# MLP blocks 1 to 10 of 11 computed feature-major, with the weights stationary and the 256 tokens moving

**Profiler page.** One profiled execution on the slowest core, in us unless ns is written; L12 is line 12 of the kernel. 1 busy time (PEld: TensorE's weight loads), 2 busy tenths in 40 slices (PEclk: granted clock), 3 DMA queues, 4 the chain that ended last, 5 costly groups with the idle time before them and its releaser, 6 DMA issues.

```text
span 1692.8 us, 24538 instructions
## 1 busy us (share of the span) xinstructions
PE 1670.1 (99%) x10066; PEld 1383.8 (82%) x10066; DVE 1152.0 (68%) x1835; ACT 968.3 (57%) x1522; POOL 19.9 (1%) x54
## 2 busy tenths in 40 slices
PE   9999999999999999999999999999999999999998
PEld 7778888887888888888888888888888888888886
DVE  6887875778788667555676578655575556985554
ACT  7845554577374447444667676544464456975443
POOL 1000000010000000000000000000000000000000
PEclk9999999999999999999999999999999999999999
DMA  7323355542244555455544335555555555455553
GB/s 265 125 82 132 147 183 187 178 169 107 77 168 162 180 196 188 178 195 177 210 185 153 134 124 177 218 194 190 208 192 194 181 217 187 149 187 180 193 180 143
DMA packets 41872, 291.67 MB, mean 172 GB/s; under 512 B 4673, under 2 KB 4929, under 8 KB 7713
## 3 DMA queue, kind: packets, MB, share of 16 engines
q1 hardware_dynamic: 39312, 280.68, 46.0%
q0 software_dynamic: 2304, 8.91, 1.5%
q10 hardware_dynamic: 144, 0.52, 0.1%
HBM read 289.05 MB, written 1.05 MB: 171 GB/s over the span
## 4 chain that ended last, share of the span: by engine, by line
PE 84%; DVE 10%; ACT 3%; issue 1%; DMA 1%; SPq 0%; DVEq 0%; ACTq 0%
PE pg L535 21%; PE pg L538 21%; PE pg L536 21%; PE pg L485 4%; PE pg L487 3%; PE pg L486 3%; DVE wl L2004 3%; PE ps L843 2%; PE ps L678 2%; DMA raw<-weights 1%; ACT wh L1339 1%; PE ps L892 1%; PE ps L662 1%; PE ps L964 0%; DVE hTl L2603 0%
## 5 line engine op out<-in xcount | busy, mean ns | idle before, releaser
L2004 DVE TENSOR_TENSOR wl<-raw,wh 128x1024 fp32r<-128x1024 f32 x494 | 581.3, 1220 | 183.7 <-ACT wh L1339 180.6
L535 PE MATMUL pg<-wh,hTh 128*128 128x512 f32 x1676 | 661.0, 394 | 1.3 <-ACT arena L1391 1.0
L538 PE MATMUL pg<-wh,hTl 128*128 128x512 f32 x1676 | 653.4, 390 | 0.0
L536 PE MATMUL pg<-wl,hTh 128*128 128x512 f32 x1676 | 652.5, 389 | 0.0
L1339 ACT ACTIVATE wh<-raw 128x1024 fp32r<-128x1024 f32 x522 | 522.8, 1054 | 201.7 <-DMA raw<-weights 191.4
L538 PEld LDWEIGHTS pg<-wh,hTl 128*128 128x128 f32 x1676 | 314.5, 188 | 67.0 <-DVE hTl L2070 0.3
L535 PEld LDWEIGHTS pg<-wh,hTh 128*128 128x128 f32 x1676 | 314.8, 188 | 64.0 <-ACT arena L1391 1.4
L536 PEld LDWEIGHTS pg<-wl,hTh 128*128 128x128 f32 x1676 | 315.0, 188 | 62.2
L485 PE MATMUL pg<-wh,hTh 128*128 128x512 f32 x416 | 171.4, 412 | 2.2 <-DVE wl L2004 2.2
L1445 ACT ACTIVATE arena<-pg,sm 128x256 f32<-128x256 f32 (+1 forms) x67 | 36.6, 547 | 237.4 <-PE pg L538 237.3
L487 PE MATMUL pg<-wh,hTl 128*128 128x512 f32 x416 | 163.0, 392 | 0.0
(11 more groups left out here) (406 smaller groups left out, 1322.7 us busy)
## 6 DMA issues: line engine op xcount, KB each, us to landing
raw<-weights SPq DMA_DIRECT2D x265, 1024.0 KB, 4.8
arena<-wide POOLq DMA_DIRECT2D x9, 512.0 KB, 3.7
raw<-weights SPq DMA_DIRECT2D x2, 512.0 KB, 6.4
cst<-const_tables POOLq DMA_DIRECT2D x1, 1024.0 KB, 5.3
plainh<-dist_tables POOLq DMA_DIRECT2D x2, 512.0 KB, 6.2
arena<-gate_mix POOLq DMA_DIRECT2D x1, 1024.0 KB, 8.3
x<-x_in ACTq DMA_DIRECT2D x1, 512.0 KB, 3.9
x<-x_in SPq DMA_DIRECT2D x1, 512.0 KB, 9.5
```

The source lines that it names most:

```text
L535: pe.matmul(dst, high, wh[:, slot, at], start=start, stop=False)
L536: pe.matmul(dst, high, wl[:, slot, at], start=False, stop=False)
L538: return pe.matmul(dst, low, wh[:, slot, at], start=False, stop=stop)
L2004: tt(wl[:, slot, h], raw[:, slot, h], wh[:, slot, h], ALU.subtract)\
```

**Timings so far.**

- median of 3 runs: 1694.83 us (1693.57 to 1696.85)
- span of the profiled execution: 1692.8 us
- TensorE matmuls (PE) busy: 1670.1 us, 99% of the span, 10066 matmuls
- TensorE weight loads (PEld) busy: 1383.8 us, 82%, 10066 loads
- VectorE (DVE) busy: 1152.0 us, 68%
- ScalarE (ACT) busy: 968.3 us, 57%
- chain that ended last: PE 84%, DVE 10%, ACT 3%
- DMA: 291.67 MB, mean 172 GB/s

**Computes.**

```python
def swiglu(x, w_in, w_out):
    gate, up = jnp.split(x @ w_in, 2, axis=-1)
    return (jax.nn.silu(gate) * up) @ w_out

def second_block(...):
    for layer in range(DEPTH):
        g = norm_g[layer]
        h = swiglu(rms_norm_2(x, g[0]), ffn_w_in[layer, 0], ffn_w_out[layer, 0])
        x = x + 0.5 * rms_norm_2(h, g[1])
        ...  # a mixer
        h = swiglu(rms_norm_2(x, g[4]), ffn_w_in[layer, 1], ffn_w_out[layer, 1])
        x = x + 0.5 * rms_norm_2(h, g[5])
    return x
```

**Change tried.** Blocks 1 to 10 of each MLP swap the operands: a 128x128 piece of the weights is stationary and the 256 tokens move, so a block's sums come out with features on the partitions, four 256-column regions (two gate, two up) in the two banks. The three passes of a chunk go to one region after another. A block has 96 matmuls of 256 columns instead of 48 of 512. The hidden values need no transposes then; block 0 stays as it was, with its group. The norm scale now varies along the columns: two small matmuls per MLP, in block 1, spread it over all partitions (`ROW_SCALE`). VectorE first multiplies all four regions with it, from `pg` into SBUF; ScalarE applies silu there in place; VectorE multiplies gate and up; then ScalarE takes the high part and VectorE the low part straight from SBUF, for blocks 7 to 10 after the last block. Beside what is shown, three semaphores are declared.

```diff
@@ -458,11 +458,22 @@
         FINAL_X = 4 * (DEPTH - 1) + 4 * 6
         X_AT = KF - KD
         MERGED_AT = 12
-        EARLY = range(X_AT // 2)
-        LATE = range(X_AT // 2, KF // 2)
-
-        def ff_part(hid, j):
-            return hid[:, :, FF_PART * j:FF_PART * (j + 1)]
+
+
+        FIRST_ROWS = V(0, 512).rearrange("p (m f) -> p m f", m=M)
+        EARLY = range(1, X_AT // 2)
+        LATE = range(X_AT // 2, FF_BLOCKS)
+        ROW_SCALE = V(5120, S)
+        NORMS_BEFORE_FFN = (3, 5, 6, 8)
+
+        def feature_sums(j):
+
+            return V(1024 + 1024 * (j % 2))
+
+        def feature_hidden(j):
+
+            v = V(3072 + 512 * (j - LATE[0]), 512) if j in LATE else feature_sums(j)[:, 0:512]
+            return v.rearrange("p (k s) -> p k s", k=2)
 
         GROUPS_BEFORE_HYB = DEPTH * 18 + 15 + 8
 
@@ -1000,19 +1011,58 @@
                 gemm(D, (512,) * 2, ("evac_dve",) * 2, chunk0=MERGED_AT, inside={(0, 2): merged_half(1)},
                      tail=first_tile(X_AT) if last_layer else first_tile_rest, early=None if last_layer else first_halves)
 
-            def ffn(following=None):
-                hid = V(0, 2 * FF).rearrange("p (m f) -> p m f", m=M)
-                for j in range(FF_BLOCKS):
-                    gemm(D, (512,), ("evac_dve",), chunk0=X_AT, head=j == 0)
-                    if j and j - 1 in EARLY:
-                        pe.wait_ge(sem["evac_dve"], st.evacs["evac_dve"] - 1)
-                        transpose_groups(hid, (j - 1,), 0)
-
-                def late():
-                    pe.wait_ge(sem["evac_dve"], hidden_done)
-                    transpose_groups(hid, LATE, 0)
-                hidden_done = st.evacs["evac_dve"]
-                gemm(FF, (512,) * 2, ("evac_dve",) * 2, between=late,
+            def feature_block(inside):
+
+
+                pe.wait_ge(sem[st.history[-2][0]], st.history[-2][1])
+                pair = st.block % 2
+                for u in range(2):
+                    slot = st.used % SPLIT_SLOTS
+                    for i in range(4):
+                        unit_ready(st.used, i, 512)
+                        k = 4 * u + i
+                        high, low = hTh[:, X_AT + k, :], hTl[:, X_AT + k, :]
+                        for f in range(4):
+                            at = slice(512 * i + P * f, 512 * i + P * (f + 1))
+                            last = split_product(pg[:, 2 * pair + f // 2, S * (f % 2):S * (f % 2) + S], wh[:, slot, at],
+                                                 wl[:, slot, at], high, low, k == 0 and f % 2 == 0,
+                                                 k == KD - 1 and f % 2 == 1)
+                        if i == 3:
+                            last.then_inc(sem["unit_used"], 1)
+                        if (u, i) in inside:
+                            inside[u, i]()
+                    st.used += 1
+                st.evacs["evac_dve"] += 1
+                st.history.append(("evac_dve", st.evacs["evac_dve"]))
+                st.block += 1
+
+            def ffn(number, following=None):
+                gemm(D, (512,), ("evac_dve",), chunk0=X_AT, head=True)
+                first_done = st.evacs["evac_dve"]
+
+                def row_scale():
+
+                    pe.wait_ge(sem["rs_ready"], NORMS_BEFORE_FFN[number])
+                    for m in range(M):
+                        last = pe.matmul(ps[:, bank_of(groups["made"] + 1), tile(m)], RS[:, m:m + 1].broadcast_to([P, P]),
+                                         ident, start=True, stop=True)
+                    last.then_inc(sem["rows_ready"], 1)
+
+                def first_hidden():
+
+                    pe.wait_ge(sem["evac_dve"], first_done)
+                    transpose_groups(FIRST_ROWS, (0,), 0)
+
+                for j in range(1, FF_BLOCKS):
+                    if j == 2:
+                        c.wait("rows_read")
+                    feature_block({(1, 0): row_scale, (1, 2): first_hidden} if j == 1 else {})
+                for j in range(1, FF_BLOCKS):
+                    groups["made"] += 1
+                    for ch in (2 * j, 2 * j + 1):
+                        for m in range(M):
+                            group_of[(ch, m)] = groups["made"]
+                gemm(FF, (512,) * 2, ("evac_dve",) * 2,
                      tail=(lambda n: None) if following is None else first_tile(following))
 
             def hybrid():
@@ -1316,12 +1366,12 @@
                 gdn(l)
                 retention()
                 merge_out(l)
-            ffn(following=0)
+            ffn(0, following=0)
             hybrid()
-            ffn(following=X_AT)
-            ffn(following=0)
+            ffn(1, following=X_AT)
+            ffn(2, following=0)
             recurrent()
-            ffn()
+            ffn(3)
 
 
         @block.scalar
@@ -1395,15 +1445,16 @@
 
             made = [0]
 
-            def split_groups(gs, dst, gain=None):
+            def split_groups(gs, dst, gain=None, src=None):
 
                 for g in gs:
                     bank = bank_of(made[0])
                     made[0] += 1
                     c.wait("tr_done")
                     if gain is None:
+                        v = ps[:, bank, :] if src is None else src
                         last = act.activation(hTh[:, dst + 2 * g:dst + 2 * g + 2, :],
-                                              ps[:, bank, :].rearrange("p (k s) -> p k s", k=2), ACT.Copy)
+                                              v.rearrange("p (k s) -> p k s", k=2), ACT.Copy)
                     else:
                         for j in range(2):
                             k = 2 * g + j
@@ -1757,21 +1808,38 @@
                 c.step(act.activation(E8, E8, ACT.Exp, scale=-1.0))
                 act.activation(LAM, E8, ACT.Ln, bias=1.0).then_inc(sem["lam_ready"], 1)
 
+            def feature_high(j):
+
+                c.wait("hid_ready")
+                made[0] += 1
+                act.activation(hTh[:, 2 * j:2 * j + 2, :], feature_hidden(j), ACT.Copy).then_inc(sem["tr_high"], 1)
+
             def ffn(aside=None):
-                hid = V(0, 2 * FF).rearrange("p (m f) -> p m f", m=M)
                 for j in range(FF_BLOCKS):
                     st.used += 2
                     pump(st.used + 2)
-                    act.wait_ge(sem["unit_used"], st.used)
-                    read_pair(ff_part(hid, j), 2 * (st.block % 2), ACT.Silu, FF_PART).then_inc(sem["silu_done"], 1)
+                    if j == 0:
+                        act.wait_ge(sem["unit_used"], st.used)
+                        read_pair(FIRST_ROWS, 2 * (st.block % 2), ACT.Silu, FF_PART).then_inc(sem["silu_done"], 1)
+                    else:
+                        if j == 1:
+                            c.wait("rows_ready")
+                            act.activation(ROW_SCALE, ps[:, bank_of(made[0] + 1), 0:S], ACT.Copy)\
+                               .then_inc(sem["rows_read"], 1)
+                            split_groups((0,), 0)
+                        elif j - 1 in EARLY:
+                            feature_high(j - 1)
+                        act.wait_ge(sem["evac_dve"], st.evacs["evac_dve"] + 1)
+                        gate = feature_sums(j)[:, 0:512]
+                        act.activation(gate, gate, ACT.Silu).then_inc(sem["silu_done"], 1)
                     st.evacs["evac_dve"] += 1
                     st.block += 1
-                    if j and j - 1 in EARLY:
-                        split_groups((j - 1,), 0)
                 pump(st.used + 3)
+                for j in LATE:
+                    feature_high(j)
                 if aside:
                     aside()
-                gemm_out(FF, lambda: split_groups(LATE, 0))
+                gemm_out(FF)
 
             def hybrid():
                 raw3 = V(0, 3072).rearrange("p (m f) -> p m f", m=M)
@@ -2067,8 +2135,8 @@
                     c.wait("tr_high")
                     if gain is None:
                         h = slice(dst + 2 * g, dst + 2 * g + 2)
-                        last = tt(hTl[:, h, :], ps[:, bank, :].rearrange("p (k s) -> p k s", k=2), hTh[:, h, :],
-                                  ALU.subtract)
+                        v = ps[:, bank, :] if src is None else src
+                        last = tt(hTl[:, h, :], v.rearrange("p (k s) -> p k s", k=2), hTh[:, h, :], ALU.subtract)
                     else:
                         for j in range(2):
                             k = 2 * g + j
@@ -2680,24 +2748,52 @@
                 log_sigmoid(rp("lam"))
                 c.step(ts(LAM, LAM, 8.0, None, ALU.mult))
 
+            def feature_low(j):
+
+                c.wait("tr_high")
+                made[0] += 1
+                tt(hTl[:, 2 * j:2 * j + 2, :], feature_hidden(j), hTh[:, 2 * j:2 * j + 2, :], ALU.subtract)\
+                    .then_inc(sem["tr_low"], 1)
+
+            def feature_block(j):
+
+                sums = feature_sums(j)
+                parts = sums.rearrange("p (f s) -> p f s", f=4)
```

(33 more changed lines are left out.)

**Predicted.** The prediction took gapless TensorE matmuls as the bound. Narrower matmuls +14.4 us, saved transposes -18.0 us and the row of scales 1 us summed to about -2.6 us, giving 1693 us, range 1680 to 1711.

**After the run.** The edit cost 0.53% of the run time.

| | before | after |
|---|---|---|
| median | 1694.74 us (4 runs) | 1703.72 us (4 runs, 1702.99 to 1704.4) |
| ratio | | 1.0053, 95% interval 1.0041 to 1.0065 |
| span of the profiled execution | 1692.8 us | 1701.2 us |

The forecast was 1693 us, slightly faster; the time lies inside the range given, but on the slower side.

The account below looks back on a forecast made before the run.

Parts of the forecast that it names:

- a sum of 2.6 us less than before: Whole kernel: +14.4 us for matmuls, -18.0 us for transposes, 1 us for the row of scales; about -2.6 us.
- the cost of a 256-column matmul: Changed blocks: 0.117 us per matmul, read from the small projection, so 96 make 11.26 us a block.
- The old matmul: Blocks before the change: 0.227 us per 512-column matmul, so 48 make 10.90 us a block.
- the mechanism: 40 blocks on TensorE: more, narrower matmuls cost +14.4 us, against -18.0 us for transposes that go.
- The transposes: Ten blocks in each of four MLPs: four transposes cost 0.45 us a block, so dropping them saves 18.0 us.
- The two small matmuls per MLP: Row of scales in each MLP: adds two small matmuls, an estimated 1 us in all.
- nothing else moves the end: VectorE reads two 512-column banks and ScalarE waits, but idle time and double-buffered sums keep this from the end.
- The way to the other side: Changed blocks: weight loads stretch the step to 0.122 us, a block to 11.71 us, +32.4 us; time 1710 us.

**Why the forecast missed.**

The forecast was 1693 us, from a sum of 2.6 us less than before; measured was 9.0 us more. A step is the time from one matmul's start to the next one's.

- **The main cause: the change doubles the number of matmuls in 40 blocks, and each fp32r matmul with 128 stationary columns costs 13.3 ns beside its columns.** At the full clock (granted 1.00, the 2.4 GHz level) 512 columns are 213.3 ns and took 226.7; 256 are 106.7 ns and took 120.0. So a block that took 10.88 us as 48 matmuls takes 11.52 as 96, and 40 blocks pay 25.6 us. Shown both ways: the old kernel with only the matmuls cut in two was 25.0 us slower (1719.23 against 1694.21 us), and the changed kernel with 512 columns per matmul was 25.4 us faster than with 256 (1678.35 against 1703.72 us; it left out half of the weight pieces).
- **What failed in the prediction** is the cost of a 256-column matmul: the sum took it as 0.117 us, read from a small projection elsewhere in the kernel, and it is 0.120. That is 2.7 ns, but over 3840 matmuls 10.3 us, and it turned the sign. The projection's tiles have 16 and 32 stationary columns there, where the changed blocks have 128; with the weight pieces cut to 32 columns the changed kernel itself took 0.118 us a step. So the rows that were read had the right moving operand and the wrong stationary one. The old matmul was taken as 0.2271 us and is 0.2267 (+0.8 us over the blocks).
- **Right: the mechanism and the other terms.** The added matmuls against the saved transposes were the whole matter. The transposes were put at 18.0 us, and are 18.2 by the traces (4.56 us in each of the four MLPs). The two small matmuls per MLP that spread the norm scale over the partitions were put at 1 us in all and take 1.7 (0.43 us per MLP); each of these fp32 matmuls shows as two records. Together: 10.3 + 0.8 + 0.7 - 0.2 = 11.6 us between the forecast and the measured difference.
- **Right: nothing else moves the end.** VectorE's work grows from 1152.0 to 1193.7 us and ScalarE now waits for it, as the prediction said; yet changed blocks follow each other on TensorE at 11.52 us, 96 x 0.1200, with no gap.
- **The way to the other side was named**, with a step of 0.122 us and 1710 us, but for a reason that the runs don't bear out: a load that fills the step. Half as many stationary columns took the step from 0.1200 to 0.1133 us, not to the 0.107 of the moving columns. With 32 the loads' records (108 ns) no longer overlap and lie some 10 ns apart, yet the step is 0.118 us. And at 512 moving columns, where the load has twice the time to hide, the charge is the same 13.3 ns. So a lack of time to hide the load is not what binds. The stationary width does enter, by a way that stays open: a part of each load that never overlaps isn't excluded.
- The swapped orientation and the three sums into one region cost nothing by themselves: tokens stationary at 256 columns also took 11.52 us a block, and so did the changed kernel with the three passes over the regions taken apart (1703.95 us).

The Trainium skill, page "TensorE: Matmul & The Clock Gate", section "Wait — 56ns, not 53.3ns?", gives the gap between back-to-back matmuls as the moving columns at 2.4 GHz and about 2.5 ns, a fixed cost per matmul. With 128 stationary columns the form is that of this trace, columns plus a charge, but the size differs: 13.3 ns were measured for fp32r with a weight load per matmul. And the charge isn't fixed here: it was 6.7 ns with 64 stationary columns. By the page's figure the doubled count would have cost an estimated 40 x 48 x 2.5 ns = 4.8 us, and the change would have paid; the measurement decides.

**What to carry to other kernels.**

Swapping the operands saves transposes, but where it shortens the moving side it adds matmuls, and the two have to be priced against each other. With 256 tokens moving in place of 512 weight columns the count doubled, and here the charges of 48 more matmuls per block (0.64 us) were more than the four transposes that they saved (0.44 to 0.47 us). Price a matmul as its columns plus a charge, and take the charge from rows with the same type, moving width and stationary width. Where the net is a small difference of two large terms, each nanosecond of the step counts as often as the matmul runs: 3840 times here, 3.8 us.

**What the runs showed of the hardware.**

With 256 columns moving in fp32r, the charge beside the columns depends on the stationary width: 32 columns 11.1 ns, 64 columns 6.7 ns, 96 columns 9.4 ns, 128 columns 13.3 ns. From 64 to 128 it grows nearly in step with the width; 32 stands apart, and the small projection with 16 and 32 columns showed nearly the same step, 0.117 us. Why is open; load and output were only narrowed together, with 256 columns moving and one run for each narrower width. Load records lasted 108, 134, 161 and 192 ns at these widths, about 0.85 ns a column over a constant part of some 80 ns, and loads with a 0.19 us record start every 0.12 us, so neighbouring ones overlap. The Trainium skill ("TensorE: Matmul & The Clock Gate", section "LDWEIGHTS (loading the stationary operand)") puts a load at its columns divided by 1.2 GHz, 0.83 ns a column: the slope agrees, but the rule has no constant part, and the records are longer by it.
